# An encoder layer on eight cores: the next job's rows begun in the fourth head pair, inverse roots by logarithm and exponential

## The diff under test

1. **Early rows.** The next job's first 11 rows (EARLY) are made in the fourth head pair: row i is squared at step N = 75 + 2 i (`early_tile`), scaled one step later, transposed two and evicted three steps later. The rest are made in the output stage from step 2 on (`output_tile`), which now has 17 steps. While they are early, rows go through one PSUM bank (PT7). SP starts their loads after the last scores of head pair 3 and after the last rotary scatter.
2. **Three x tiles** in place of four, at places that are free in the fourth head pair for the first rows and at others for the later ones.
3. **Inverse roots by exponential.** Each 1/sqrt(v) is exp(-ln(v)/2) on ScalarE; the reciprocals on VectorE go, in the rows, in the layer norm and in the output.
4. **Output over two banks.** One square with one sum over 1024 columns, and one scaling over 1024 columns; the addition of the two sums goes.
5. **Rotary tables in parts.** VectorE's part is split over four steps (2, 3, 4 and 6 of the first stage; 5, 6, 7 and 11 of an output stage), the sines stand at 4 and at 9.
6. **Weights.** The first group's have a tile of their own, `wgr`, loaded by GpSimd after the last attention step and ahead of the output stores. The second and third groups' are loaded after the 16 stores have been started and before they are waited for.
7. SP in place of ACT loads the post gain, after the last attention step.

```diff
+def early_tile(job, N, delay):
+    at = N - FIRST_STEP - delay
+    if job + 1 < NJOB and at >= 0 and at % 2 == 0 and at // 2 < EARLY:
+        return at // 2
+    return None
+
+def output_tile(job, t, delay):
+    n = EARLY + t - 2 - delay
+    if job + 1 < NJOB and EARLY <= n < len(first_tiles(job + 1)):
+        return n
+    return None
...
 SP, after attention's rotary transfers
+                if tiles:
+                    e.wait_ge(sem["pe_score"], m.at("pe_score", (job, 3 * NSTEP - 1)))
+                    for bt in range(2):
+                        e.wait_ge(sem["rp_out%d" % bt], m.at("rp_out%d" % bt, (job, 3)))
+                    load_x(job + 1, tiles[0], 0)
+                    load_gain(job + 1)
+                    for n in range(1, EARLY + 3):
+                        load_x(job + 1, tiles[n], n)
...
 POOL, output stage
+                    e.wait_ge(sem["pe_pv"], m.at("pe_pv", (job, 3, NSTEP - 1, 1)))
+                    load_w(job + 1, 0)
                 for t in range(NTE):
                     e.wait_ge(sem["dve_out"], m.at("dve_out", ("ot", job, t)))
                     e.dma_start(out=yd[job]...)
+                if job + 1 < NJOB:
+                    for w in (1, 2):
+                        e.wait_ge(sem["pe_out"], m.at("pe_out", (job, NTE - 1, w % 2)))
+                        load_w(job + 1, w)
...
 ACT, rows
-                e.activation(out=ss[s], in_=ss[s], func=AF.Sqrt, bias=eps_rms, scale=1.0 / D).then_inc(sem["act_norm"], 1)
+                e.activation(out=ss[s], in_=ss[s], func=AF.Ln, bias=eps_rms, scale=1.0 / D).then_inc(sem["act_norm"], 1)
+                m.put("act_norm", ("ln", job, n))
+                e.wait_ge(sem["act_norm"], m.at("act_norm", ("ln", job, n)))
+                e.activation(out=ss[s], in_=ss[s], func=AF.Exp, scale=-0.5).then_inc(sem["act_norm"], 1)
...
 DVE, output step
-                        for nh in range(2):
-                            ins = e.scalar_tensor_tensor(out=ots[s][:, nh * 512:(nh + 1) * 512], in0=PB[2 * (tt % 3) + nh], scalar=a0,
-                                                         in1=gpb[:, nh * 512:(nh + 1) * 512], op0=ALU.mult, op1=ALU.mult)
+                        e.scalar_tensor_tensor(out=ots[s], in0=PSALL[:, c0:c0 + 1024], scalar=ssE[:, tt:tt + 1], in1=gpb,
+                                               op0=ALU.mult, op1=ALU.mult).then_inc(sem["dve_out"], 1)
...
 ACT, layer norm
-                e.activation(out=rstd, in_=m2, func=AF.Sqrt, bias=eps_ln, scale=1.0).then_inc(sem["act_c2"], 1)
+                e.activation(out=rstd, in_=m2, func=AF.Ln, bias=eps_ln, scale=1.0).then_inc(sem["act_c2"], 1)
+                e.activation(out=rstd, in_=rstd, func=AF.Exp, scale=-0.5).then_inc(sem["act_c2"], 1)
```

More of the change, by code:

```diff
@@ L1036, in scalar_program @@
                         first_residuals(job, (11, 13, 16).index(n))
+                    row = early_tile(job, N, 0)
+                    if row is not None:
+                        norm_rows(job + 1, row)
                     if hp == 3 and n in (15, 19, 23):
@@ L1040, in scalar_program @@
                 inverse(job, 3, 3)
[L1041 to L1042 removed]
+                for t in range(NTE + 1):
                     if t < NTE:
                         out_squares(job, t)
[L1045 to L1048 removed]
+                    row = output_tile(job, t, 0)
+                    if row is not None:
+                        norm_rows(job + 1, row)
+                    if t == 9 and job + 1 < NJOB:
+                        rope_sines(job + 1)
         def vector_program(e):
```

322 lines of the change are left out of this document (163 added, 159 removed).

## The program it belongs to

```python
h = rms_norm(x, norm_pre)                      # x / sqrt(mean(x^2) + 1e-6) * gain
z = h @ w_in                                   # q, k, v, attention gate, conv a, conv b, conv gate
q, k = rope_partial(q), rope_partial(k)        # cos, sin of position * inverse frequency
attn = dilated_mixture_attention(q, k, v) * silu(g_attn)   # windows (128,1), (512,4), (2048,16)
u = depthwise_conv31(a * sigmoid(b)) + conv_b
conv = (silu(layer_norm(u)) @ w_pw + b_pw) * silu(g_conv)
y = concatenate([attn, conv]) @ w_out
return x + rms_norm(y, norm_post)
```

## The kernel as it stood

| | us |
|---|---|
| median of 3 runs (1961.65 to 1965.08) | 1961.82 |
| the profiled execution | 1962.05 |
| its span on the slowest core (core 4) | 1960.3 |
| spans of the eight cores | 1944.9 to 1960.3 |
| PE busy | 1484.1 (76%) |
| DVE busy | 1056.7 (54%) |
| ACT busy | 944.4 (48%) |
| POOL busy | 391.3 (20%) |

### One profiled run, no edit

How to read it: one execution, slowest core, us unless ns; L and a number is a source line. 1 busy time by engine, 2 the same in 40 slices (tenths; PEclk the granted TensorE clock), 3 DMA queues, 4 the chain that set the end, 5 groups by cost and what they waited for, 6 DMA issues and landing times.

```text
span 1960.3 us, 30944 instructions; the slowest of 8 cores (1944.9 to 1960.3 us)
## 1 busy us (share of the span) xinstructions
PE 1484.1 (76%) x10568; PEld 752.9 (38%) x10704; DVE 1056.7 (54%) x1464; ACT 944.4 (48%) x1486; POOL 391.3 (20%) x347
## 2 busy tenths in 40 slices
PE   1687899788674568789978876556878998878675
PEld 1343334444442234333445443223433343444432
DVE  5653430577757855352057774785534413665846
ACT  3541543466663443253356665444615433666742
POOL 0000130144430000022013443010000301332521
PEclk9998999988797979899988878887889999899798
DMA  7433424434455753432623445575432234232446
GB/s 184 144 55 64 93 69 118 94 79 93 104 176 178 242 119 55 91 74 68 150 62 89 97 89 204 176 232 151 87 59 61 74 98 108 68 96 84 120 135 209
DMA packets 170025, 222.97 MB, mean 114 GB/s; under 512 B 87952, under 2 KB 138768, under 8 KB 168720
## 3 DMA queue, kind: packets, MB, share of 16 engines
q1 hardware_dynamic: 88128, 107.73, 19.4%
q0 software_dynamic: 40848, 59.98, 15.9%
q10 hardware_dynamic: 40896, 53.28, 8.9%
HBM read 189.59 MB, written 50.33 MB: 122 GB/s over the span
## 4 chain that ended last, share of the span: by engine, by line
PE 48%; DVE 15%; issue 11%; DMA 9%; ACT 7%; SPq 3%; POOL 3%; POOLq 2%; DVEq 0%; ACTq 0%
PE psall L609 26%; PE psall L640 5%; PE psall L740 5%; DMA s_AR<-s_AR 4%; PE psall L677 3%; DMA y<-s_AR 3%; PE psall L720 3%; DVE s_AR L1250 3%; DVE s_AR L1223 3%; POOLq L470 2%; PE psall L662 2%; POOL s_AR L552 2%; ACT s_AR L1022 2%; PE psall L628 2%; SPq L402 2%
## 5 line engine op out<-in xcount | busy, mean ns | idle before, releaser
L609 PE MATMUL psall<-s_hT,s_wblk 128*128 128x512 bf16 (+1 forms) x2670 | 595.0, 374 | 30.0 <-ACT s_AR L892 9.2
L609 PEld LDWEIGHTS psall<-s_hT,s_wblk 128*128 128x128 bf16 x2752 | 254.2, 100 | 313.1 <-issue 56.4
L1022 ACT ACTIVATE s_AR<-psall 128x1024 bf16<-128x1024 f32 x288 | 287.5, 1019 | 116.4 <-PE psall L720 113.9
L1223 DVE TENSOR_TENSOR s_AR<-s_AR,s_cb 128x1024 bf16<-128x1024 bf16 x288 | 267.8, 943 | 122.5 <-ACT s_AR L1022 120.7
L740 PE MATMUL psall<-s_AR 128*128 128x128 bf16 x2304 | 215.8, 245 | 97.6 <-DVE s_AR L1223 94.2
L740 PEld LDWEIGHTS psall<-s_AR 128*128 128x128 bf16 x2304 | 156.9, 109 | 152.9 <-issue 141.3
L598 PE MATMUL psall<-s_cb,s_AR 128*128 128x128 bf16 x640 | 68.0, 271 | 193.6 <-DVE s_AR L1064 176.3
L720 PE MATMUL psall<-s_AR 64*128 64x128 bf16 x2304 | 149.5, 259 | 48.7 <-DMA s_AR<-s_AR 26.1
L677 PE MATMUL psall<-s_wblk,s_hT 128*128 128x512 bf16 x618 | 151.1, 390 | 2.1 <-issue 1.4
L509 POOL TENSOR_TENSOR s_catA<-s_AR 64x512 bf16<-64x512 f32 x96 | 147.1, 1532 | 9.7
L598 PEld LDWEIGHTS psall<-s_cb,s_AR 128*128 128x128 bf16 x640 | 52.5, 121 | 217.2 <-issue 215.8
(11 more groups left out here) (89 smaller groups left out, 1717.8 us busy)
## 6 DMA issues: line engine op xcount, KB each, us to landing
s_AR<-xw SPq DMA_DIRECT2D x119, 512.0 KB, 6.5
y<-s_AR POOLq DMA_DIRECT2D x48, 512.0 KB, 5.7
vscr<-s_AR SPq DMA_DIRECT2D x96, 192.0 KB, 2.2
s_AR<-vscr ACTq DMA_DIRECT2D x12, 1536.0 KB, 7.7
s_AR<-vscr ACTq DMA_DIRECT2D x12, 960.0 KB, 5.2
s_AR<-vscr ACTq DMA_DIRECT2D x12, 816.0 KB, 6.8
s_wblk<-wcv POOLq DMA_DIRECT2D x12, 768.0 KB, 11.6
s_AR<-s_AR SPq DMA_DIRECT2D x192, 48.0 KB, 2.2
```

The costliest lines, as they stand in the source:

```text
L609: ins = e.matmul(ps, lhsT=wblk[slot][:, kc, c0:c0 + 128], rhs=cols(kc), start=(kc == 0), stop=(kc == 7))
L1022: e.activation(out=P[N % 3], in_=PSALL[:, b0:b0 + 1024], func=AF.Exp, scale=0.125).then_inc(sem["act_exp"], 1)
L1223: e.tensor_tensor(out=pt, in0=pt, in1=step_mask(s).unsqueeze(1).to_broadcast([128, 8, 128]), op=ALU.mult).then_inc(sem["dve_mask"], 1)
```

## Timing with the edit

The kernel now needs 2.2% less time.

The changed kernel takes 1919.5 us (median of 4 runs) against 1961.7, a ratio of 0.978 with a 95% interval of 0.976 to 0.980. The forecast was 1931, with 1903 to 1957 as its range. The profiled execution took 1919.58 us; core 0 is now the slowest, with a span of 1917.6. Executions in which one die ran at a lower clock are left out of every ratio here.

A forecast was written before the change was run, and what follows sets the result against it. In the output stage no engine was near full; VectorE's steps ran nearly without a gap, and GpSimd's drain held the end. From 1962, -29.9 - 32.6 - 4 + 2 - 8 + 40 + 2 = -30.5 gave 1931 us, range 1903 to 1957.

The forecast's parts named there:

- Output step: Output stages: one 1024-column scaling replaces two of 512; a step falls from 5.77 to 5.2 us with an x load, 4.77 without.
- The third scaling: Start of the output stage: the third row waits for the first store behind the weight load, put at +18 us.
- The one value of 5.2: Output steps with an x load: 5.2 us each, limited by DMA, bounds 4.8 and 6.0.
- ScalarE's loop of 9.5 us: Late output steps: row scaling, transposes, output matmuls and ScalarE's squares, logarithms and exponentials span two steps, 4.77 us a step.
- The end of the output stage: After the last store, the stage still waits for two weight loads: 17.3 us plus 1.2 around it.
- Rival 4: Output stage's end: the drain costs only what one load costs, 8.9 us; -17 us, kernel 1914; chance 0.08.
- The last output stage and the gain: Last output stage -4 us, with 1 us charged for the post gain; the gain in the other two jobs +2.
- the shift passes on whole: Layer norm: 2.7 us saved in each of three jobs reaches the stage in full, as value stores follow activations; -8.
- Early rows: Fourth head pair: eleven added rows cost 20 us, twice, +40 in all; bounds 12 and 28 each.
- Rival 1: Fourth head pair: idle ScalarE and VectorE time absorbs early rows, costing 12 us instead of 20, twice; kernel 1915; chance 0.18.
- Rival 2: Steps 87 to 95: row scalings stretch 1.9 us each beside GpSimd; 6.5 us per job, kernel 1944; chance 0.18.
- rope's stall of 18 us is split up here too: First stage: splitting the rotary tables was set against slower rows from three x tiles; +2 us, bounds -5 to +6.

## Looking back

### Why the prediction was right in its sign and what it missed

- *Sign and size.* Right: faster, 0.978 where 0.984 was forecast. The terms missed in both directions, and the sum was 11.5 us too high.
- *Output step.* Right in the sum, less so in the step. The third scaling was forecast at +18 and came at +18.8; all rows were to be out at 94 and were out at 93.5 on core 0 (687.3 - 593.75), in the next job at 97.5 for 99.1 (medians of the eight cores: 92.5 and 94.9). The one value of 5.2 stands for steps from 4.4 to 6.4, by whether VectorE waits for a store. ScalarE's loop of 9.5 us, 4.77 a step, was added up wrongly: its terms give 9.33 and 4.67. It was not the bound of a step without an x load, 4.39.
- *The end of the output stage.* Mechanism right, size off. I read the 18.28 us of the earlier trace rows as the time of two loads and took 17.3. From the last addition to the next stage's first matmul is 16.4 on core 0 and, in the next job, 14.7 (medians 16.0 and 14.9), for 18.5 forecast. In the kernel before six x loads moved beside the two: the weights landed 15.3 us after their issue, and 11.2 in the changed kernel, where only a store is beside them. The issues from 689 to 712 us before (core 4), and from 687 to 704 after:

```profile
s_AR<-xw SPq DMA_DIRECT2D x6, 512.0 KB, 7.4
s_wblk<-wcv POOLq DMA_DIRECT2D x2, 768.0 KB, 15.3
```
```profile
s_wblk<-wcv POOLq DMA_DIRECT2D x2, 768.0 KB, 11.2
```

  By the medians 2.5 and 3.6 us of the 4.0 and 7.1 by which the output terms were too small are this one's. Rival 4's 8.9 was nearer to the drain's own row (11.6 and 10.8) than my 17.3, but the last store's landing (3.69) stands in front of the drain in the chain, so the gain over my sum was 2.5 and 3.6 us, not the 8.4 that it named.
- *The last output stage and the gain.* -5.6 for -4. The charge of 1 us a job for the post gain has no row: in the run with the output's edits alone, which leaves the gain on ScalarE's queue, the last stage took 78.6, in the changed kernel 79.0.
- *Layer norm.* The step that failed is "the shift passes on whole". The shift was 2.7 as priced, but the stage lost 4.5: the copy on GpSimd and the value store behind it were a second delay, and in the kernel before they stand on the chain that ended last (12.7 and 3.5 us of it). The run without these copies measures it, 1.3 us a job; 0.5 stays open.
- *Early rows.* 18.4 and 16.7 us for a forecast of 20 each, inside its bounds of 12 and 28. ScalarE's wait at the start was 7.05 and 5.88 us in the first job (cores 0 and 4) and 2.82 and 3.26 in the next, for 6 priced in both; the end cost 3.1 for 2. By the run with three fewer a row in between cost 0.6, within what that stretch varies; priced were 1.1 (20 less 6 and 2, over eleven). Rival 1's total of 1915 is near the result, but not by its mechanism: the rows cost 17.5 us, not 12. Rival 2 fell in size: row scalings take 1.28 here too but for one or two a job, 15.21 and 16.22 us for eleven, where rival 2 had 6.5 us a job. Busy time of row scalings from 535 to 594 and from 1148 to 1204 us (length, DVE, clock, DMA share, GB/s):

```profile
535.00:594.00 59.00, 15.21 (x11) 0.72 0.66 193
1148.00:1204.00 56.00, 16.22 (x11) 0.77 0.67 210
```

  One of them took 2.38 beside a product of GpSimd's (589.12, L544), and two others stood beside products of the same line and took 1.32 and 1.31 (569.55 and 579.22). The Trainium skill (SBUF — State Buffer, Who interferes with whom) calls the ports that VectorE shares with GpSimd an exclusive lock, and says that a VectorE instruction with two SBUF inputs contends with a GpSimd instruction that reads SBUF. The trace agrees on the one of 2.38 and not on the other two. The copy of 12.7 us can be the same contention from the other side, through some 20 VectorE instructions; the runs show that it waited, not what it waited for.
- *First stage.* The step that failed, and the largest miss: "+2", from "rope's stall of 18 us is split up here too" and a tile's cycle of 8.3 for three rows. The cycle is right (8.2). The credit for the split was wrong. Four tiles gave back 5.4, the place of the sines and the last part 4.2, together 9.6 of 10.8: where rows wait for loads, the sines at step 4 stand in front of the next row's square on ScalarE and wait for VectorE's third part, and the rows of VectorE wait behind them. Splitting VectorE's part moved the stall and didn't take it away. The bounds of -5 to +6 were too narrow because both effects were netted before they were bounded.
- *What the forecast did not ask.* It never priced the change without its largest part, and it took the ends of the convolution stages as given, where the drain cost 7 to 9 us and the clock behind it 2. The last rows of the kernel before had run beside two loads and GpSimd's drain. Taking rows out of that stage brought the loads and the drain into the open, and what was won there (19.5 and 25.5 us) is what the early rows and the first stage cost (35.1 and 10.8).

### What to carry to other kernels

Work that is moved away from a stage pays only down to what else ends that stage. Here the rows had run in the shadow of two loads and a drain, and moving 11 of them was worth nothing until the drain was put ahead of the loads (21 us on its own; with it, the early rows, their weight tile and the rotary parts came to 26 us). A drain at a barrier belongs ahead of whatever the next stage needs late. When a change takes a buffer from a load ring, price the stage in which nothing else hides the landing, and bound each effect before adding them up.

### What the runs showed of the hardware

- GpSimd's drain waits until the loads that GpSimd has issued have landed. It took 11.61, 10.79 and 9.61 us behind two, two and one of 768 KB to 1 MB, and 2.26 us with none in front; on all eight cores and in all jobs of both kernels it ends 1.2 us after the second weight load of an output stage has landed, and 0.2 us after the one load of a convolution stage.
- A GpSimd copy of 128x256 that takes 0.40 us took 12.5 to 12.7 us beside an unbroken row of VectorE instructions with two SBUF inputs, in every job and on every core of the kernel before. It ended 0.25 us after the last of the row (core 4). Other copies do get in: in the changed kernel four take 0.63 to 0.72 us beside the same row, with four products at 0.88 in place of 0.68, and then one takes 8.56 (core 0, 247 to 265 us).
- After 10.48 us without a matmul TensorE's granted clock was 0.71 over the next 6.1 us (1.00 is the full one of its two levels), and the first matmuls of 512 columns started 0.38 and 0.43 us apart; after 1.60 us without one it was 1.00, and they started 0.22 apart. This was worth 1.6 to 2.3 us a job.
- Two weight loads of 768 KB from GpSimd's queue landed after 15.3 us beside six x loads and after 11.2 beside one store.
